# Two buffers in place of three for the local output of the WKV unit stage

### What is the reference?

```python
def step(state, inp):
    r_t, w_t, k_t, v_t, a_t, b_t = inp
    sa = jnp.einsum('dbhij,dbhj->dbhi', state, a_t)
    state = (state * w_t[..., None, :] + sa[..., :, None] * b_t[..., None, :]
             + v_t[..., :, None] * k_t[..., None, :])
    y_t = jnp.einsum('dbhij,dbhj->dbhi', state, r_t)
    return state, y_t

state0 = jnp.zeros((2, B, H, N, N), f32)
_, ys = lax.scan(step, state0, xs)
y = jnp.moveaxis(ys[:, 0] + ys[::-1, 1], 0, 1)
...
bonus = jnp.sum(r * k * r_k.astype(f32), axis=-1, keepdims=True) * v
return (y + bonus).reshape(B, S, RW_WIDTH)
```

### Which lines change?

`local_out` has two buffers instead of three, indexed by the unit's parity; the semaphores that count its landed stores become two, and the waits of ScalarE, VectorE and SyncE on them follow. The writer of unit m thus waits for the store of unit m-2, where it waited for that of unit m-3.

```diff
-        local_out = [ph.sb(f"local_out{i}", [P, 2, P]) for i in range(3)]
+        local_out = [ph.sb(f"local_out{i}", [P, 2, P]) for i in range(2)]
...
-                sp.dma_start(local[n], local_out[n % 3][:, :, :]).then_inc(s[f"local{n % 3}"], 16)
+                sp.dma_start(local[n], local_out[par][:, :, :]).then_inc(s[f"local{par}"], 16)
...
-            for i in range(3):
-                sp.wait_ge(s[f"local{i}"], 16 * len(range(i, NI, 3)) + 16)
+            for par in range(2):
+                sp.wait_ge(s[f"local{par}"], NI * 8 + 16)
...
-            for i in range(3):
-                act.sem_inc(s[f"local{i}"], 16)
+            act.sem_inc(s["local0"], 16)
+            act.sem_inc(s["local1"], 16)
...
-                act.wait_ge(s[f"local{n % 3}"], n // 3 * 16 + 16)
+                act.wait_ge(s[f"local{par}"], j * 16 + 16)
...
-                    nc.scalar.copy(local_out[n % 3][ys, 0, :], ob[h][ys, 0:P]).then_inc(s["y_evac"], 1)
+                    nc.scalar.copy(local_out[par][ys, 0, :], ob[h][ys, 0:P]).then_inc(s["y_evac"], 1)
...
-                    nc.vector.tensor_scalar(local_out[n % 3][:, 1, 64 * h:64 * h + 64], vz[par][:, 64 * h:64 * h + 64], tr[0][:, 384 + h:385 + h], None, ALU.mult).then_inc(s["bonus_evac"], 1)
+                    nc.vector.tensor_scalar(local_out[par][:, 1, 64 * h:64 * h + 64], vz[par][:, 64 * h:64 * h + 64], tr[0][:, 384 + h:385 + h], None, ALU.mult).then_inc(s["bonus_evac"], 1)
...
-                    dve.wait_ge(s[f"local{m % 3}"], m // 3 * 16 + 16)
+                    dve.wait_ge(s[f"local{pm}"], jm * 16 + 16)
                     products(m, pm)
...
-                nc.vector.tensor_tensor(local_out[n % 3][ys, 0, :], ob[h][ys, 192:192 + P], local_out[n % 3][ys, 0, :], ALU.add).then_inc(s["sum_evac"], 1)
+                nc.vector.tensor_tensor(local_out[par][ys, 0, :], ob[h][ys, 192:192 + P], local_out[par][ys, 0, :], ALU.add).then_inc(s["sum_evac"], 1)
```

More of the change, by code:

```diff
@@ L1160, in unit_phase @@
             "bonus_evac", "x_evac", "xf_ready", "xf_evac", "q_ready", "q_evac", "wz_ready", "wz_evac",
-            "out_ready", "carry_evac", "y_evac", "own_evac", "sum_evac", "carry0", "carry1", "local0", "local1", "local2", "passed")}
+            "out_ready", "carry_evac", "y_evac", "own_evac", "sum_evac", "carry0", "carry1", "local0", "local1", "passed")}
         block = ph.ctx.enter_context(nc.Block())
```

### Where does the old version spend its time?

One profiled execution on the slowest core, in us unless ns is written; L12 is line 12 of the kernel. 1 busy time (PEld: TensorE's weight loads), 2 busy tenths in 40 slices (PEclk: granted clock), 3 DMA queues, 4 the chain that ended last, 5 costly groups with the idle time before them and its releaser, 6 DMA issues. The chain is left out here.

```text
span 3551.0 us, 56035 instructions
## 1 busy us (share of the span) xinstructions
PE 3364.8 (95%) x20921; PEld 2210.4 (62%) x20921; DVE 2381.0 (67%) x4134; ACT 1465.5 (41%) x3398; POOL 518.6 (15%) x776
## 2 busy tenths in 40 slices
PE   8999999999999997999999986899999989999998
PEld 6787788444444444888888874567667664444444
DVE  3555554699988972676777766677777777864444
ACT  4445445434434442333333314566666642112222
POOL 1242234200000000222222210000000002222121
PEclk9999999999999998999999998899999999999999
DMA  4443444713124123544434455100000026532121
GB/s 157 142 155 125 137 137 149 249 57 120 61 97 140 66 68 122 152 140 116 120 113 122 115 167 185 53 12 12 12 15 12 13 94 242 171 136 80 54 80 39
DMA packets 312215, 376.25 MB, mean 106 GB/s; under 512 B 121756, under 2 KB 233832, under 8 KB 309552
## 3 DMA queue, kind: packets, MB, share of 16 engines
q1 hardware_dynamic: 298544, 362.66, 31.1%
q10 hardware_dynamic: 13440, 10.49, 0.9%
HBM read 205.31 MB, written 167.77 MB: 105 GB/s over the span
## 5 line engine op out<-in xcount | busy, mean ns | idle before, releaser
L1998 PE MATMUL at_g<-at_kT,at_qz 64*128 64x512 f32 x1088 | 300.8, 634 | 21.4 <-DVEq L1923 16.1
L656 PE MATMUL cv_pj<-u_room,w 128*128 128x257 f32 (+1 forms) x1344 | 302.8, 383 | 3.2 <-ACT cv_zwin L333 1.3
L2023 PEld LDWEIGHTS at_pb<-at_v,at_attT 128*128 128x128 f32 x2176 | 251.4, 193 | 64.6 <-issue 47.0
L656 PEld LDWEIGHTS cv_pj<-u_room,w 128*128 128x128 f32 (+1 forms) x1344 | 246.4, 186 | 58.2 <-issue 18.2
L2023 PE MATMUL at_pb<-at_v,at_attT 128*128 128x128 f32 x2176 | 266.8, 280 | 13.0 <-ACT at_attT L1906 13.0
L1306 DVE TENSOR_TENSOR un_su<-un_sc,corner_room 128x448 f32<-128x448 f32 x320 | 184.8, 619 | 60.0 <-PE un_sc L1372 56.8
L1078 PE MATMUL rs_tm<-w,rs_uT 128*128 128x512 f32 x480 | 207.9, 593 | 3.4 <-ACTq L963 3.4
L1078 PE MATMUL rs_tm<-w,x_pair 128*128 128x512 f32 x416 | 189.0, 614 | 18.3 <-ACTq L963 14.1
L656 PE MATMUL cv_pj<-cv_uT,w 128*128 128x257 f32 (+1 forms) x896 | 200.4, 381 | 0.0
L1906 ACT COPY at_attT<-at_tb 128x512 f32<-128x512 f32 x272 | 147.4, 587 | 117.4 <-PE at_tb L2015 117.2
L1998 PEld LDWEIGHTS at_g<-at_kT,at_qz 64*128 64x128 f32 x1088 | 127.8, 190 | 98.7 <-issue 72.3
(11 more groups left out here) (343 smaller groups left out, 6902.7 us busy)
## 6 DMA issues: line engine op xcount, KB each, us to landing
scratch_packs<-pack_room SPq DMA_DIRECT2D x19, 2048.0 KB, 6.7
pack_room<-scratch_packs SPq DMA_DIRECT2D x54, 640.0 KB, 4.0
un_pk<-scratch_packs SPq DMA_DIRECT2D x26, 640.0 KB, 4.1
w<-in_w_in_dram SPq DMA_DIRECT2D x6, 2048.0 KB, 14.4
scratch_gate<-rs_tok_out SPq DMA_DIRECT2D x40, 256.0 KB, 2.4
scratch_q_kT<-rs_qk_out SPq DMA_DIRECT2D x40, 256.0 KB, 3.4
pack_room<-scratch_tblk SPq DMA_DIRECT2D x160, 64.0 KB, 4.1
scratch_local<-un_local_out SPq DMA_DIRECT2D x80, 128.0 KB, 1.7
```

Of the source, the lines that this page charges most:

```text
L656: last = nc.tensor.matmul(pj[n % 3][0:r, 0:HALF], w[:, c, m * P:m * P + r], uT[b % 2][:, c, HALF * hf:HALF * hf + HALF], start=(c == 0), s ...
L1998: last = nc.tensor.matmul(gb[m][:, c * 512:(c + 1) * 512], qz[par][rows, h, :], kT[rows, h, at:at + 512], start=True, stop=True)
L2023: last = nc.tensor.matmul(pb[h % 2][:, 0:P], attT[h % 2][:, c, :], v[:, c, h * P:(h + 1) * P], start=(c == 0), stop=(c == count - 1))
```

### What were the times without the change?

| what | value |
|---|---|
| time, median of 3 runs | 3551.93 us (3548.64 to 3552.76) |
| the profiled execution: time, span | 3552.76 us, 3551.0 us |
| busy over the span | PE 95%, DVE 67%, ACT 41%, POOL 15% |
| unit stage | about 1395 to 2080 us |
| busy in 1600 to 1700 us | PE 98.33 us, DVE 69.88 us |
| waits of VectorE in 1420 to 2060 us | for `un_ob` of PE 83.2 us, for `un_xq` 69.2 us |

### What did the forecast say?

The prediction took TensorE, 98% busy, to pace the unit stage at 8.53 us per unit. Carry part 22.6 us plus kept part 3 us made about 25 us, less a little: 3575 us, 8 times in 10 between 3560 and 3590.

### What happened to the run time?

New time over old: 1.0122, so slower.

| | before | after |
|---|---|---|
| time, median | 3552.2 us (3548.64 to 3552.76) | 3592.67 us (3588.3 to 3603.19) |
| ratio | | 1.0122, 95% interval 1.0107 to 1.0138 |
| span of the profiled execution | 3551.0 us | 3588.6 us |
| start of the span to the first local store | 1411.97 us | 1408.56 us |
| carry part (first local store to the 21st) | 170.18 us | 204.29 us |

The change costs 40.5 us. In the profiled execution it is 37.6 us: +34.1 in the carry part, +4.6 in the kept part, and -3.4 and +2.3 outside the unit stage, which the change doesn't touch.

What follows compares the result with a forecast made beforehand.

Steps and rivals of the forecast that it cites:

- The direction and the wait: Unit stage: slower by over 0.2% (chance 0.88), as VectorE's write waits for the store issued just now, with nothing removed.
- Room: Unit stage, from VectorE's idle: landings up to about 1.6 us after issue free in carry part, 1.9 us in kept part.
- one for one: Unit stage: what overruns the room delays TensorE's score products and corner products by the same amount.
- The kept part hides it, but for about 3 us: Kept part: landings take 1.7 us, so almost all 60 units hide the wait; a few late ones cost about 3 us.
- 22.6 us for the landings in the carry part: Carry part, 20 units: 12 x 0.45 + 8 x 2.15 us of landings beyond the room, 22.6 us.
- the 0.45 of the sum: Carry part: overrun in us counted for each of 12 units, where the median landing is 2.0 us.
- late landings that might vanish: Carry part: a little less than 25 us, as slow landings may shift; rival has collisions disappear, 3554 us, within 0.2%: 0.10.
- Behind the 256 KB carry store: Carry part: the local store stands behind that store; median landing 2.0 us, 8 of the first 20 took 3.4 to 3.9.

### Why was the prediction wrong?

The forecast was slower, 3575 us (3560 to 3590); measured were 3592.67 us, 40.5 us more than before and not 23. The direction and the wait held; the size did not, because a second effect, TensorE's clock, was missing and the landings were put a few us too low. The unit stage has 80 units: the first 20 are the carry part, the other 60 the kept part.

- **The main cause.** With two buffers VectorE may write the next unit's bonus only when the store issued just before has landed, and the products of the whole unit stand behind that wait. Keeping three buffers and tightening the wait alone gave 3597.57 us, the full loss. Giving the 20 units of the carry part, which also store 256 KB of carry data ahead of the local output, their third buffer back gave 3556.46 us. So 36 of the 40 us lie in those 20 units, where the landing takes 1.9 to 4.1 us and only about 1.6 us are free.
- **Room, said to be 1.6 us in the carry part and 1.9 us in the kept part: right.** Where the granted clock stayed at 1.00, a carry unit took the landing time plus 6.9 us (2.0 gave 8.9, 3.7 gave 10.6), so 8.53 us are exceeded from 1.63 us on. In the kept part it was the landing plus 6.6 (3.7 gave 10.3), a room of 1.9 us. At a clock of 1.00 the overrun is passed on one for one, as forecast.
- **The kept part hides it, but for about 3 us: nearly right.** It grew by 4.6 us in the profiled execution, 3.2 of them in the one unit whose store landed in 3.8 us; with two buffers there alone the kernel lost 5 us. In one execution with three buffers and the tight wait the part grew by 17 us: 12 us in the six units with landings of 3.3 to 4.0 us, and 3.3 us in a unit behind one of them whose own landing was on time and whose granted clock was 0.76.
- **22.6 us for the landings in the carry part: a few us short.** The kernel before had 9 landings of 3.4 us or more among the 20, not the 8 that the prediction counted, and the changed one had 10. (A landing of 2.0 us overran by 0.37 us, not by the 0.45 of the sum.) The 20 landings sum to 58.7 us, less 20 x 1.62 us of room is 26.3 us, and the prediction even took something off for late landings that might vanish; they did not. Each late landing goes with an instruction-load packet that starts 0.5 to 2 us after the store, and such packets met the stores of the later-running units as they had met those of the kernel before.
- **The step that failed: no term for TensorE's clock.** The sum passed the overrun on "one for one", took TensorE's work as constant and added nothing else. But the late landings leave TensorE idle (1.89 us in the unit of the 4.1 us landing), and behind some of them the granted clock fell from 1.00 to 0.50, that is to 1.2 GHz: eight products took 2.07 us instead of 1.16. Six of the 20 units have a granted clock below 1.00 (0.72 to 0.85), and these six alone exceed landing plus 6.9 us, by 0.86, 0.77, 0.84, 0.87, 2.56 and 1.5 us (the last of the twenty, which took 8.18 us before and not 8.53, is measured against 6.55), together 7.4 us. 26.3 + 7.4 = 33.7 us of the 34.1 us that the carry part grew by, with landings read to 0.1 us. The unit with 2.56 had an early landing, 1.9 us; it paid for the late one before it. Without the 7.4 us the time would have been about 3585 us, an estimate, inside the range. The rest of the miss is the landings (26.3 us, not 22.6 and a little less), 1.6 us in the kept part, and about 3 us by which the median of the runs grew more than the profiled execution. With TensorE kept busy by thrown-away products the clock stayed at 1.00 with landings just as late. This share is worked out from one trace, not isolated by a run, and it varies: in the profiled execution with three buffers and the tight wait, where the clock fell in three units of this part, it comes to about 2 us.
- **"Behind the 256 KB carry store": right, and worth more than the sum said.** With the local store issued first the kernel took 3564.44 us; landings were 1.7 us, three late instead of ten, the clock 1.00, and the carry part 176.3 us instead of 204.3. That instruction packets make the landing late rests on where they stand in six traces; no run took them away, so their part as a cause stays argued.

### What carries over to other kernels?

Before a buffer is taken out of a rotation, look where its next writer stands. If the store that the writer must wait for goes out only after the instruction that this same engine has just finished, the whole landing time is on the engine's path, and the room is read as the engine's idle behind the writer. Take the landings store by store, not by their median, and put the small store whose landing someone waits for ahead of the large one. A wait that makes TensorE idle in a stage where it was busy 98% may cost its clock too, and then the units behind pay as well.

### What was not expected of the hardware?

In the carry part one 16 KB packet of instruction loading goes with each store that lands in 3.4 to 4.1 us instead of 2.0; in the kept part many stores with such a packet landed on time, in 1.7 to 2.0 us. The granted clock fell behind some late landings only: with a landing of 3.7 us, and TensorE idle for 1.5 us behind it, it stayed at 1.00 in the first unit and fell in the sixteenth. In the latter the next unit, whose own landing took 1.9 us, still lost 2.56 us.
